# Queries and keys projected with tokens on partitions, normed along rows, and loaded by transposing transfers

## The edit

- Query and key units turn round: 128 tokens times 512 features (eight heads of 64 or four of 128), with the normed input as the stationary side; key and value of branch A are one unit of 256 columns. The number of query and key units and their matmuls stay.
- The norm is along rows: ScalarE squares with the scale 1/sqrt(head size), VectorE reduces each head's squares, ScalarE takes logarithm and exponential of a few numbers per row for a batch of two to four units. VectorE multiplies three quarters of the units by the inverse roots, ScalarE the others. The matmul against ones is gone.
- The gains of queries and keys are multiplied into one row that only keys get, on GpSimd, from a float32 copy of the normed key.
- All units go to DRAM as rows of tokens, 128 KB per unit, through eight buffers; the staging rows are gone.
- Attention A, M and B load queries and keys by transposing transfers, the dilated ones with strided rows. Memory keys go from SBUF to SBUF by a transposing transfer.
- Six PSUM banks hold projections, not five, and the two that held the sums are gone from the norm.

```diff
-NA = 5
+NA = 6
 NX = 8
 NSQ = 3
-NLN = 3
-NSST = 6
+NGK = 3
+NSST = 8
+NST = 4
...
+def token_units():
+
+    units, batches, at = [], [], {}
+
+    def unit(kind, t, s, w, arr):
+        units.append(U(kind, t, s, w, arr))
+        return len(units) - 1
+
+    def event(slot, *e):
+        at.setdefault(slot, []).append(e)
+
+    chunk = (("kv", "kv", "KA"), ("n", "qa", "QA"), ("n", "kb0", "KB0"))
+    for kind, w, arr in chunk:
+        made = [unit(kind, 0, s, w, arr) for s in range(4)]
+        batches += [made] if kind == "kv" else [made[0:2], made[2:4]]
+    for t in range(1, NTT):
+        for s in range(4):
+            batches.append([unit(kind, t, s, w, arr) for kind, w, arr in chunk])
...
+    mk = [unit("n", 0, s, "mk", "MK") for s in range(4)]
+    batches += [mk[0:2], mk[2:4]]
     for s in range(4):
...
+        unit("mv", 0, s, "mv", None)
+    for w, arr in (("qb0", "QB0"), ("qm", "QM"), ("kb1", "KB1"), ("qb1", "QB1"), ("kb2", "KB2"), ("qb2", "QB2")):
+        made = [unit("n", j // 4, j % 4, w, arr) for j in range(32)]
+        batches += [made[i:i + 2] for i in range(0, 32, 2)]
+    return units, batches, at
+
+
+def heads_of(u):
+
+    return (2, 64) if u.arr == "KA" else (8, 64) if u.arr == "QA" else (4, 128)
...
-    QA = dt_s("sQA", [4, 128, NT])
-    KA = dt_s("sKA", [128, NT])
-    QB = dt_s("sQB", [12, 128, NT])
-    KB = dt_s("sKB", [12, 128, NT])
-    QM = dt_s("sQM", [4, 128, NT])
+    QA = dt_s("sQA", [NT, 512])
+    KA = dt_s("sKA", [NT, 256])
+    QB = dt_s("sQB", [3, NT, 512])
+    KB = dt_s("sKB", [3, NT, 512])
+    QM = dt_s("sQM", [NT, 512])
...
-        for ui in range(nu):
-            put("proj", ui)
-            put("first", ui)
-            if final_use[units[ui].w] == ui and units[ui].w in following:
+        for ui in range(nu + 4):
+            if ui < nu:
+                put("proj", ui)
+            elif ui < nu + 3:
+                fill_v(v_work[ui - nu])
+            if ui in closes:
+                put("red", ui - 1)
+                put("nr", closes[ui])
+            if ui < nu:
+                put("sq", ui)
+            for i in mult_at.get(ui, []):
+                put("mult", i)
+            if ui - 1 in norm_no and ui not in closes:
+                put("red", ui - 1)
+            for i in mult_at.get(ui - 2, []):
+                put("hstore", i)
...
+                    b = (ui + 4) % NA
+                    mem = u.w in ("mk", "mv")
+                    src, w, n = (mhT if mem else hT[u.t]), wt[W[u.w][3]], 256 if u.kind == "kv" else 512
+                    q.wait_ge(s_ht, (32 if mem else 4 * u.t) + u.s + 1)
                     free_bank(b)
...
-                            if u.kind == "f":
-                                h = pe.matmul(bank[b][:, :], lhsT=w[:, kc, u.wcol:u.wcol + 128], rhs=src[:, kc, :], **st)
...
+                    for kc in range(8):
+                        if u.w in W_HALVES:
+                            if kc == 0:
+                                q.wait_ge(s_wh[W_HALVES.index(u.w)], 16)
+                            elif kc == 4:
+                                q.wait_ge(s_w[W[u.w][3]], 16 * nth[u.w])
+                        else:
+                            q.wait_ge(s_w[W[u.w][3]], 16 * nth[u.w])
+                        h = pe.matmul(bank[b][:, 0:n], lhsT=src[:, kc, 128 * u.s:128 * u.s + 128], rhs=w[:, kc, 0:n],
+                                      start=kc == 0, stop=kc == 7)
                     h.then_inc(s_proj, 1)
-                    freed[b] = [(s_qk, f_no[ui])] if u.kind == "f" else [(s_va, v_no[ui])]
...
-                    pe.matmul(bank[b][:, :], lhsT=(ones128 if units[ui].hd == 128 else onesblk)[:], rhs=sqb[ui % NSQ][:],
-                              start=True, stop=True).then_inc(s_ss, 1)
...
-                elif kind == "first" and key[0] in sq_a:
+                elif kind == "sq":
                     ui, = key
-                    q.wait_ge(s_ss, feats[max(ui - NSQ + 1, 0)])
+                    u, a = units[ui], bank[(ui + 4) % NA]
                     q.wait_ge(s_proj, ui + 1)
-                    act.activation(out=sqb[ui % NSQ][:], in_=bank[ui % NA][:, :], func=AF.Square).then_inc(s_sqa, 1)
-                elif kind == "rest" and units[key[0]].kind == "f":
+                    if ui in norm_no:
+                        n, hd = heads_of(u)
+                        q.wait_ge(s_red, max(norm_no[ui] - NSQ + 1, 0))
+                        act.activation(out=sqb[norm_no[ui] % NSQ][:, 0:n * hd], in_=a[:, 0:n * hd], func=AF.Square,
+                                       scale=float(hd ** -0.5)).then_inc(s_sq, 1)
+                    if u.kind == "kv":
+                        act.activation(out=VA[:, 4 * u.t + u.s, :, :], in_=a[:, 128:256].rearrange("p (k c) -> p k c", k=2),
+                                       func=AF.Copy).then_inc(s_va, 1)
+                    elif u.kind == "mv":
+                        act.activation(out=MV[:, u.s, :], in_=a[:, :], func=AF.Copy).then_inc(s_va, 1)
+                elif kind == "nr":
+                    b, = key
+                    n = sum(heads_of(units[i])[0] for i in batches[b])
+                    q.wait_ge(s_red, norm_no[batches[b][-1]] + 1)
+                    if b >= NST:
+                        q.wait_ge(s_md, mults_until(b - NST)[0])
+                        q.wait_ge(s_ma, mults_until(b - NST)[1])
+                    act.activation(out=stb[:, 1, b % NST, 0:n], in_=stb[:, 0, b % NST, 0:n], func=AF.Ln,
+                                   bias=EPS).then_inc(s_nl, 1)
+                    q.wait_ge(s_nl, b + 1)
+                    act.activation(out=stb[:, 1, b % NST, 0:n], in_=stb[:, 1, b % NST, 0:n], func=AF.Exp,
+                                   scale=-0.5).then_inc(s_nr, 1)
+                elif kind == "mult" and key[0] in ma_no:
                     ui, = key
-                    l = lnb[ui % NLN]
-                    q.wait_ge(s_qk, feats[max(ui - NLN + 1, 0)])
-                    q.wait_ge(s_ss, f_no[ui])
-                    act.activation(out=l[:], in_=bank[5 + ui % 2][:, :], func=AF.Ln, scale=1.0 / units[ui].hd,
-                                   bias=EPS).then_inc(s_ln, 1)
-                    q.wait_ge(s_ln, f_no[ui])
-                    act.activation(out=l[:], in_=l[:], func=AF.Exp, scale=-0.5).then_inc(s_rs, 1)
+                    a, k = bank[(ui + 4) % NA], sst_no[ui]
+                    if ui in gk_no:
+                        o = gk[gk_no[ui] % NGK]
+                        q.wait_ge(s_gk, max(gk_no[ui] - NGK + 1, 0))
+                    else:
+                        o = sst[k % NSST]
+                        q.wait_ge(s_sst[k % NSST], 16 * (k // NSST))
+                    q.wait_ge(s_nr, batch_of[ui] + 1)
+                    r = stats(1, ui)
+                    for hh in range(4):
+                        h = act.activation(out=o[:, 128 * hh:128 * hh + 128], in_=a[:, 128 * hh:128 * hh + 128], func=AF.Copy,
+                                           scale=r[:, hh:hh + 1])
+                    h.then_inc(s_ma, 1)
...
+                elif kind == "red":
                     ui, = key
...
-                        dve.tensor_copy(out=cpb[:], in_=a[:, :]).then_inc(s_cp, 1)
...
-                        dve.tensor_tensor(out=sqb[ui % NSQ][:], in0=cpb[:], in1=cpb[:], op=ALU.mult).then_inc(s_sqd, 1)
...
+                    n, hd = heads_of(units[ui])
+                    k, b = norm_no[ui], batch_of[ui]
+                    q.wait_ge(s_nr, max(b - NST + 1, 0))
+                    q.wait_ge(s_sq, k + 1)
+                    dve.tensor_reduce(out=stats(0, ui), in_=sqb[k % NSQ][:, 0:n * hd].rearrange("p (h d) -> p h d", h=n),
+                                      axis=mybir.AxisListType.X, op=ALU.add).then_inc(s_red, 1)
...
+                elif kind == "mult" and key[0] in md_no:
                     ui, = key
...
+                    n, hd = heads_of(units[ui])
+                    a, k = bank[(ui + 4) % NA], sst_no[ui]
+                    if ui in gk_no:
+                        o = gk[gk_no[ui] % NGK]
+                        q.wait_ge(s_gk, max(gk_no[ui] - NGK + 1, 0))
+                    else:
+                        o = sst[k % NSST]
                         q.wait_ge(s_sst[k % NSST], 16 * (k // NSST))
...
-                        o_ap = stg[u.row % 2][:, :].rearrange("p (r pos) -> p r pos", r=u.dil)[:, :, u.t * npl:(u.t + 1) * npl]
-                        a_ap = a_ap.rearrange("p (pl r) -> p r pl", r=u.dil)
...
-                    dve.scalar_tensor_tensor(out=o_ap, in0=a_ap, scalar=par[:, u.gcol:u.gcol + 1], in1=l_ap, op0=ALU.mult,
-                                             op1=ALU.mult).then_inc(s_qk, 1)
+                    q.wait_ge(s_nr, batch_of[ui] + 1)
+                    dve.tensor_tensor(out=o[:, 0:n * hd].rearrange("p (h d) -> p h d", h=n),
+                                      in0=a[:, 0:n * hd].rearrange("p (h d) -> p h d", h=n),
```

(158 more changed lines are left out.)

111 lines of the change are left out of this document (21 added, 90 removed).

## The computation

```python
def rms_norm(x, gain):
    y = x * rsqrt(mean(x * x, axis=-1, keepdims=True) + EPS) * gain

def encoder_layer(x, mem, ...):                # x: (N, S, 1024)
    h = rms_norm(x, g_mix)
    proj = h @ w_in                            # 1024 x 8960
    qa, ka, va, qb, kb, vb, qm, gate_logits = split(proj)
    # branch A: window of 128 tokens to each side, 8 query heads, 2 key heads of 64, a sink, ALiBi
    qa, ka = rms_norm(qa per head, gq_a), rms_norm(ka per head, gk_a)
    oa = banded_attention(qa, ka, va, ...)
    # branch B: 3 groups of 4 heads of 128; (window, dilation) = (128, 1), (512, 4), (2048, 16);
    #           position m*dil + r is entry m of subsequence r
    qb, kb = rms_norm(qb per head, gq_b), rms_norm(kb per head, gk_b)
    ob = dilated_attention(qb, kb, vb, ...)    # groups weighted by their softmax denominators
    # branch M: cross-attention to 256 memory tokens, 4 heads of 128
    mk, mv = split(rms_norm(mem, g_mem) @ w_mem_kv)
    om = memory_attention(rms_norm(qm per head, gq_m), rms_norm(mk per head, gk_m), mv)
    gates = sigmoid(gate_logits + b_gate)
    x = x + sum(gates * (branches @ w_branch)) @ w_out
    h2 = rms_norm(x, g_mlp)
    return x + square(relu(h2 @ w_up)) @ w_down
```

## Where the time went without the edit

| what | number |
|---|---|
| time, median of 3 runs | 2601.83 us (2563.9 to 2915.71) |
| the profiled execution's own time | 2562.36 us |
| its span, slowest core | 2561.3 us |
| TensorE matmuls busy | 2464.6 us (96%) |
| VectorE / ScalarE / GpSimd busy | 1314.9 / 1099.1 / 406.1 us |
| chain that ended last | TensorE 87%, DMA 6%, issue 2%, ScalarE 2%, VectorE 1% |
| TensorE busy, 400 to 500 us and 500 to 600 us | 99.53 us and 99.53 us |
| TensorE busy, 200 to 300 us | 89.14 us, DMA share 0.91 |
| TensorE busy, 1200 to 1300 us | 99.42 us, DMA share 0.70 |
| data moved | 370.28 MB in 257904 packets |

### One profiled run, no edit

How to read it: one execution, slowest core, us unless ns; L and a number is a source line. 1 busy time by engine, 2 the same in 40 slices (tenths; PEclk the granted TensorE clock), 3 DMA queues, 4 the chain that set the end, 5 groups by cost and what they waited for, 6 DMA issues and landing times.

```text
span 2561.3 us, 43591 instructions; the slowest of 8 cores (2539.9 to 2561.3 us)
## 1 busy us (share of the span) xinstructions
PE 2464.6 (96%) x14006; PEld 1180.0 (46%) x14268; DVE 1314.9 (51%) x2102; ACT 1099.1 (43%) x1936; POOL 406.1 (16%) x452
## 2 busy tenths in 40 slices
PE   6998899999999999999998999999999999999999
PEld 3553344444444445554554444444444444444444
DVE  4775568887555446555665888741322213122231
ACT  5785677777676764465553111130211202021120
POOL 2221000000000012233333766600000000000000
PEclk9999999999999999999999999999999999999999
DMA  7779765554344577658687999892020211202010
GB/s 168 171 184 159 152 137 127 124 124 121 99 117 108 161 219 200 171 192 233 196 260 239 295 320 318 272 304 84 20 74 25 58 42 42 83 9 74 25 41 34
DMA packets 257904, 370.28 MB, mean 145 GB/s; under 512 B 70868, under 2 KB 197076, under 8 KB 252276
## 3 DMA queue, kind: packets, MB, share of 16 engines
q1 hardware_dynamic: 222884, 294.57, 37.5%
q0 software_dynamic: 34800, 72.89, 15.4%
HBM read 274.53 MB, written 148.96 MB: 165 GB/s over the span
## 4 chain that ended last, share of the span: by engine, by line
PE 87%; DMA 6%; issue 2%; ACT 2%; DVE 1%; SPq 0%; POOL 0%; DVEq 0%; ACTq 0%; POOLq 0%
PE p_b L1062 17%; PE p_b L1051 17%; PE p_b L978 15%; PE p_b L1014 11%; PE p_b L1011 6%; PE p_b L1026 6%; PE p_b L852 4%; PE p_b L1038 4%; PE p_b L805 3%; PE p_b L992 2%; DMA sGT<-t_gob 2%; DMA sQB<-t_sst 1%; DMA t_wt<-w_mem_kv 1%; DMA t_wt<-w_in 1%; DMA t_xt<-x 1%
## 5 line engine op out<-in xcount | busy, mean ns | idle before, releaser
L978 PE MATMUL p_b<-t_hT,t_wt 128*128 128x512 bf16 x2063 | 497.9, 382 | 18.9 <-DVE t_sst L1248 10.8
L1062 PE MATMUL p_b<-t_wdn,t_upT 128*128 128x512 bf16 x2007 | 441.2, 379 | 2.2
L1051 PE MATMUL p_b<-t_h2Tt,t_wup 128*128 128x512 bf16 x2007 | 441.0, 379 | 2.2
L1182 ACT ACTIVATE t_rl<-p_b 128x512 f32<-128x512 f32 x256 | 152.8, 597 | 673.7 <-PE p_b L1051 672.0
L1014 PE MATMUL p_b<-t_hT,t_wt 128*128 128x512 bf16 x1480 | 353.8, 383 | 10.1 <-ACT t_tgb L1149 7.2
L978 PEld LDWEIGHTS p_b<-t_hT,t_wt 128*128 128x128 bf16 x2112 | 206.1, 98 | 261.4 <-issue 24.9
L1395 DVE TENSOR_TENSOR t_upT<-t_rl 128x512 bf16<-128x512 f32 x256 | 177.2, 693 | 269.1 <-ACT t_rl L1182 269.1
L1051 PEld LDWEIGHTS p_b<-t_h2Tt,t_wup 128*128 128x128 bf16 x2048 | 200.4, 98 | 241.6
L1062 PEld LDWEIGHTS p_b<-t_wdn,t_upT 128*128 128x128 bf16 x2048 | 200.4, 98 | 241.6
L1401 DVE TENSOR_TENSOR t_x<-p_b,t_x 128x512 f32<-128x512 f32 x64 | 44.3, 692 | 391.9 <-PE p_b L1062 391.9
L1149 ACT ACTIVATE t_tgb<-p_b,t_par 128x512 f32<-128x512 f32 x192 | 132.0, 688 | 199.4 <-PE p_b L1014 183.7
(11 more groups left out here) (106 smaller groups left out, 2635.0 us busy)
## 6 DMA issues: line engine op xcount, KB each, us to landing
sGT<-t_gob POOLq DMA_DIRECT2D x192, 128.0 KB, 3.9
t_gr<-sGT SPq DMA_DIRECT2D x64, 384.0 KB, 10.5
t_xt<-x SPq DMA_DIRECT2D x32, 512.0 KB, 5.9
t_xr<-x SPq DMA_DIRECT2D x32, 512.0 KB, 11.0
y<-t_xr SPq DMA_DIRECT2D x32, 512.0 KB, 10.7
t_x<-y SPq DMA_DIRECT2D x32, 512.0 KB, 4.7
y<-t_x SPq DMA_DIRECT2D x32, 512.0 KB, 2.9
t_wt<-w_in POOLq DMA_DIRECT2D x15, 1024.0 KB, 13.9
```

Of the source, the lines that this page charges most:

```text
L978: h = pe.matmul(bank[b][:, :], lhsT=w[:, kc, u.wcol:u.wcol + 128], rhs=src[:, kc, :], **st)
L1051: h = pe.matmul(bank[b][:, :], lhsT=wup[:, kc, c * 128:(c + 1) * 128], rhs=h2Tt[t % 2][:, kc, :], start=kc == 0, stop=kc == 7)
L1062: h = pe.matmul(bank[b][:, :], lhsT=upT[:, c, s * 128:(s + 1) * 128], rhs=wdn[:, c, half * 512:(half + 1) * 512], start=c == 0, stop=c == 31)
L1182: act.activation(out=rl[n % 2][:], in_=bank[n % 3][:, :], func=AF.Relu).then_inc(s_relu, 1)
```

## On the chip

The kernel now needs 0.86% more time.

The changed kernel takes 2591.17 us (median of 8 runs, 2582.89 to 2860.47) against 2566.52 us of the kernel before on the same chip (median of 8). The ratio is 1.0086, with a 95% interval from 1.0063 to 1.0109. The forecast was 2522 us.

A forecast was written before the change was run, and what follows sets the result against it. The prediction took TensorE to bound the projection stage, the first 620 us or so. Its terms summed as 2562 - 56 (sums) + 6 (GpSimd) + 8 (stores) + 2 (transposes) = 2522 us, between 2492 and 2566 us.

The forecast's parts named there:

- 56 us of sums gone from TensorE: Projection stage: 268 units each lose a 0.21 us matmul that sums squares, 56 us less on the path.
- 6 us for GpSimd's multiplications: Runs of 32 pure key units: one 1.62 us GpSimd multiplication per key unit has hardly 0.1 us to spare; 6 us allowed.
- 8 us for stores: Projection stage: all units store 128 KB pieces through eight buffers instead of six; 8 us more of VectorE stalls allowed.
- 2 us for transposes: Loads become transposes; 48 dilated tiles have nearly 10 us each against 3.7 us of issue, so 2 us on the path.
- First failed step: Projection stage: units run on TensorE without a gap; the other engines' work must keep up with 1.73 us per unit.
- The named way to the other side: Dilated stage: scattered-row transposes at half rate, 48 tiles 3 us longer each, 144 us, ending at 2666 us; over 2% slower: 0.12.

## Afterwards

### Why the prediction was wrong

The forecast was a gain of 40 us: 56 us of sums gone from TensorE, less 6 us for GpSimd's multiplications, 8 us for stores and 2 us for transposes. The kernel became 0.86% slower instead, some 22 us.

**What held.** The matmul that sums squares was 0.21 us of each of 268 units on the path, 56 us in all. It went, and a unit fell from 1.94 us to 1.73 us. With the two new costs taken away by experiment the kernel took 0.9776 of the time before, some 57 us less. That this is so near the 56 us is in part luck: as the mean of eight cores the projections behind the token stage gave 48 us, where their 196 sums are 41 us, and the token stage gave nothing of the 15 us of its 72 sums, because a wait of 13.7 us for the memory projection's weights now stands at its end. The fear that GpSimd's multiplication of the keys would be too slow did not come true in the stretches of pure key units: it takes 1.27 us, not the 1.62 us taken for it, and TensorE runs there without a gap (100.00 us busy between 400 and 500 us). Left out altogether the gains were worth 18 us and not 6, but in the token stage (9.9 us on one core) and behind it, where the waits for store buffers were shorter.

**The main cause of the outcome** is two costs that together ate more than those 56 us: the norm of the input tiles came too late (37 us), and transposing loads cost more than plain ones (45 us). Moving the norm of the input three units ahead in the common order, alone, brought the kernel from 1.0086 to 0.9942 of the time before. Loading queries and keys by plain transfers of the same bytes (so that the attention worked on reordered numbers), alone, brought it to 0.9910. Both together gave 0.9776.

**First failed step: that the units follow each other on TensorE without a gap, because the work of ScalarE, VectorE and GpSimd for a unit fits into its 1.73 us.** It compared busy time with the length of a unit, and ScalarE and VectorE are indeed less busy than before. But every engine works through one list in order. In the token stage the squares of the next input tile stand on ScalarE behind squares that wait for the newest projection, and the scaling stands on GpSimd behind a key's gains that wait for that key's norm. TensorE waited 31 times, 44.5 us in all, for the scaled input, against 5.1 us before. The stage up to the memory keys took 235.1 us on one core instead of 207.1 us, where the missing sums alone would have saved 15 us; 13.0 us of it are the wait for the memory projection's weights at its end. The forecast had no term for the late input. With the same work three units earlier the stage took 206.8 us. With the keys' gains left out it still took 225.2 us, so GpSimd is the smaller part of it.

**Second failed step: that the transposes cost 2 us on the path.** The term was mis-sized by a factor of over twenty: 45 us. The issue time (5.6 us) and landing time (7.7 us) of quiet transposes in the MLP were taken for what 40 MB of them cost beside other traffic. The forecast looked at the dilated stage alone, which is about a third of the loss. With plain loads it shrank by 15.6 us as the mean of cores 0 to 3, attention M by 9.4 us, and the projections by 16.1 us. There, four transposes of memory keys landed only after 11.4 to 34.6 us while weights and casts filled the DMA engines. They held store buffers, and ScalarE waited 16.5 us for one of them. The 8 us that the forecast allowed for store stalls meant the store traffic; on core 0, TensorE's waits on store buffers up to 600 us rose from 10.8 us to 21.3 us, and with plain loads they were 9.2 us.

**The named way to the other side** had the right kind of cause, transposes of scattered rows beside other transfers, and the wrong size and place: 144 us in the dilated stage, where plain loads won 15.6 us (16.0 us as the mean of eight cores once the norm of the input was early too), and two thirds of the loss lay outside that stage.

The Trainium skill, in "Advanced Engine Details and Errata", section "X-Bar Transpose (TRN2)", says that transposing transfers are as fast as regular ones. This case disagrees: with the same 372.1 MB the kernel with transposes is 1.76 points slower, and at 203 GB/s in the dilated stage its DMA engines are busy 0.94 of the time, with plain loads at 211 GB/s 0.72. The Trainium skill, in "DMA: Bandwidth & Descriptors", section "Specifications", asks for transfers of at least 512 B for full rate. The traces fit that, though no run tried packet size by itself: they have 228,804 packets under 512 B with the transposes and 75,172 without.

**What stays open.** Whether the transposes cost by their packets on the DMA engines or by their time in the issuing queue wasn't separated; both rose. Nor was transposing tried without the strided rows of the dilated stage, though the loads of attention A and M have no stride and cost time too. The wait for the memory projection's weights grew from 4.4 us to 13.0 us on core 0 and stayed at 13.7 us with both costs removed. The two loads landed no slower (13.4 and 17.9 us, before 14.9 and 21.9 us) but were asked for later: the first was issued at 221.6 us, 13.5 us ahead of the first memory projection, and before at 188.8 us, 18.3 us ahead. That the new order by single token tiles, which uses the old weights until the last tile, is why, is read from the order and wasn't tried.

### What to carry to other kernels

An engine with spare time can still be late: where all engines follow one list, write down, for the work that feeds TensorE, what stands ahead of it in each queue and what that waits for, before counting busy time. When a chain of small steps replaces one matmul, move the feeding work ahead too; here three units were enough. Price a new kind of transfer in the stage where it will run, beside that stage's traffic and in its sizes, and not by one quiet example elsewhere.

### What the runs showed of the hardware that was not expected

Transposing loads turn the same bytes into many more small packets (377,822 packets in all against 277,694 with plain loads), and the mean DMA share of the dilated stage is 0.94 and not 0.72 at about the same GB/s. A small transfer can land late where the DMA engines are full: a transpose of 128 KB from SBUF to SBUF landed after up to 34.6 us.

A long wait of TensorE costs more than itself. The timeline of the changed kernel around two waits on core 3:

```profile
271.88 1.89 PE L1016 MATMUL p_b<-t_wt,t_hT 128*128 128x512 bf16 x8 [0.35 <-DVE t_sst L1281]
...
286.58 3.57 PE L1016 MATMUL p_b<-t_wt,t_hT 128*128 128x512 bf16 x8 [12.81 <-ACT t_sst L1152]
```

The same eight matmuls take 1.89 us behind a short wait and 3.57 us behind 12.81 us of idle time, at half the clock (1.2 for 2.4 GHz): the granted clock is 1.00 over the first stretch and 0.50 over the second. On core 0 the mean granted clock from 235 to 330 us was 0.86 in the changed kernel; with plain loads, where the waits in the store buffers are shorter, it was 0.92.
